# Column sums and modulation products around the layer norms of a two-layer diffusion trunk

### Which function is being tuned?

```python
sh1, sc1, g1, sh2, sc2, g2, sh3, sc3, g3 = jnp.split(mod, N_MOD, axis=-1)   # mod = silu(c) @ w_mod + b_mod
x = _layernorm(ALPHA * x + 0.5 * g1 * _swiglu(_modulate(x, sh1, sc1), w_gu[0], w_down[0]), ln_g[0], ln_b[0])
y, new_states = _token_mixer(_modulate(x, sh2, sc2), p, states)
x = _layernorm(ALPHA * x + g2 * y, ln_g[1], ln_b[1])
x = _layernorm(ALPHA * x + 0.5 * g3 * _swiglu(_modulate(x, sh3, sc3), w_gu[1], w_down[1]), ln_g[2], ln_b[2])

def _layernorm(x, g, b):
    mu = jnp.mean(x, -1, keepdims=True)
    var = jnp.mean(jnp.square(x - mu), -1, keepdims=True)
    return (x - mu) * lax.rsqrt(var + LN_EPS) * g + b
def _modulate(x, shift, scale):
    return x * (1 + scale) + shift
```

### What was edited?

The sums over blocks 0 to 6 are taken behind the last product of the stage, not ahead of it. The products of the three modulation units, one ahead of the last block's sums, one behind each broadcast, are all taken behind the second broadcast.

```diff
@@ layer_norm
                 if j == 0 or j == 2 and N_F2[l]:
                     pe.wait_ge(row_used, rows_until(l, "down" if j == 0 else "f2"))
-                gap(0)
+                sums(j)
                 pe.wait_ge(resid, 2 + KC * (j + 1) + passed(resid))
                 column(2, x[:, KC - 1, :], False).then_inc(ln_acc, 1)
                 pe.wait_ge(ln_sq, KC * (j + 1) + passed(ln_sq))
                 column(3, sq[(KC - 1) % 2], False).then_inc(ln_acc, 1)
                 pe.wait_ge(ln_mean, j + 1 + passed(ln_mean))
                 broadcast(4, 0)
-                gap(1)
                 pe.wait_ge(ln_rs, j + 1 + passed(ln_rs))
                 broadcast(5, 9)
-                gap(2)
+                for part in range(3):
+                    gap(part)
@@ ffn
-                each_unit(pe, first, U_DOWN - 1, down)
-                sums(2 * j)
-                down(lambda n: 0, first + U_DOWN - 1)
+                each_unit(pe, first, U_DOWN, down)
@@ out_proj
                 for k in range(2, U_OUT):
-                    if k == U_OUT - 1:
-                        sums(1)
                     u = u0 + k
                     unit_split(pe, l, u)
```

### Where does the old version spend its time?

How to read it: one execution, slowest core, us unless ns; L and a number is a source line. 1 busy time by engine, 2 the same in 40 slices (tenths; PEclk the granted TensorE clock), 3 DMA queues, 4 the chain that set the end, 5 groups by cost and what they waited for, 6 DMA issues and landing times.

```text
span 2311.2 us, 32352 instructions
## 1 busy us (share of the span) xinstructions
PE 2164.2 (94%) x12346; PEld 2064.7 (89%) x12346; DVE 1382.6 (60%) x2133; ACT 903.5 (39%) x1376; POOL 1177.2 (51%) x500
## 2 busy tenths in 40 slices
PE   4999998999998998999999999899998999999997
PEld 2899998889978998999989999898888889899997
DVE  4478776665664575785157879594657447645422
ACT  4433236433443526322263322633344443543222
POOL 5655566543333555655556555563324336465552
PEclk8999999999999999999999999999999999999999
DMA  7456674323232343664446668433232323344442
GB/s 279 146 199 198 217 234 137 119 82 92 89 93 79 91 124 138 200 200 155 128 130 199 200 195 288 164 118 93 73 99 86 99 73 113 107 145 124 123 123 69
DMA packets 95730, 324.68 MB, mean 140 GB/s; under 512 B 11120, under 2 KB 17392, under 8 KB 95088
## 3 DMA queue, kind: packets, MB, share of 16 engines
q1 hardware_dynamic: 88272, 313.06, 42.4%
q10 hardware_dynamic: 7328, 9.83, 1.3%
HBM read 318.65 MB, written 4.20 MB: 140 GB/s over the span
## 4 chain that ended last, share of the span: by engine, by line
PE 79%; DVE 10%; ACT 5%; issue 3%; DMA 2%; POOL 1%; SPq 0%; DVEq 0%; ACTq 0%; POOLq 0%
PE ps L715 20%; PE ps L717 20%; PE ps L716 20%; PE ps L865 2%; PE ps L866 2%; PE ps L867 2%; PE ps L916 2%; POOL wlo L682 1%; ACT x L1303 1%; PE ps L1151 1%; PE ps L1128 1%; DVE mprod L1811 1%; PE ps L1153 1%; PE ps L1152 1%; ACT whi L1227 1%
## 5 line engine op out<-in xcount | busy, mean ns | idle before, releaser
L682 POOL TENSOR_TENSOR wlo<-raw,whi 128x1024 fp32r<-128x1024 f32 (+2 forms) x496 | 1177.0, 2383 | 1096.6 <-ACT whi L1227 1071.1
L1227 ACT CAST whi<-raw 128x1024 fp32r<-128x1024 f32 (+1 forms) x496 | 511.7, 1036 | 843.6 <-DMA raw<-in_w_f 421.8
L715 PE MATMUL ps<-h_hi,whi 128*128 128x384 f32 x2176 | 738.2, 339 | 13.0 <-DVE vb L1832 5.1
L717 PE MATMUL ps<-h_hi,wlo 128*128 128x384 f32 x2176 | 731.6, 336 | 0.0
L716 PE MATMUL ps<-h_lo,whi 128*128 128x384 f32 x2176 | 731.5, 336 | 0.0
L715 PEld LDWEIGHTS ps<-h_hi,whi 128*128 128x128 f32 x2176 | 412.1, 189 | 20.1 <-POOL wlo L682 8.2
L716 PEld LDWEIGHTS ps<-h_lo,whi 128*128 128x128 f32 x2176 | 412.3, 189 | 1.0 <-issue 1.0
L717 PEld LDWEIGHTS ps<-h_hi,wlo 128*128 128x128 f32 x2176 | 411.7, 189 | 0.0
L1811 DVE SCALAR_TENSOR_TENSOR mprod<-mrow,ps 128x1024 f32<-128x1024 f32 x208 | 253.2, 1218 | 7.4
L715 PE MATMUL ps<-act_hi,whi 128*128 128x384 f32 x704 | 235.8, 335 | 3.6 <-DVE vb L1832 3.6
L717 PE MATMUL ps<-act_hi,wlo 128*128 128x384 f32 x704 | 235.2, 334 | 0.0
(11 more groups left out here) (303 smaller groups left out, 2664.7 us busy)
## 6 DMA issues: line engine op xcount, KB each, us to landing
raw<-in_w_f SPq DMA_DIRECT2D x192, 512.0 KB, 3.6
raw<-in_w_in SPq DMA_DIRECT2D x152, 512.0 KB, 3.6
mrow<-in_w_row SPq DMA_DIRECT2D x104, 512.0 KB, 4.5
raw<-in_w_down SPq DMA_DIRECT2D x64, 512.0 KB, 3.6
raw<-in_w_down SPq DMA_DIRECT2D x32, 384.0 KB, 3.2
raw<-in_w_branch SPq DMA_DIRECT2D x24, 512.0 KB, 3.5
raw<-in_w_mod SPq DMA_DIRECT2D x16, 512.0 KB, 6.4
raw<-in_w_out SPq DMA_DIRECT2D x16, 512.0 KB, 3.5
```

The costliest lines, as they stand in the source:

```text
L682: nc.gpsimd.tensor_tensor(wlo[s][:, 0:w], raw[s][:, 0:w], whi[s][:, 0:w].bitcast(F32), ALU.subtract).then_inc(w_split, 1)
L715: mm(out, hi_, xh[:, xc, :], start=start and n == 0, stop=False)
L717: last = mm(out, lo_, xh[:, xc, :], start=False, stop=stop and n == len(chunks) - 1)
L1227: act.copy(whi[s][:, 0:w], raw[s][:, 0:w]).then_inc(w_hi, 1)
```

### How long did it take before?

| what | value |
|---|---|
| median of 3 runs (range) | 2319.7 us (2313.07 to 2321.48) |
| profiled execution: own time; span | 2312.96 us; 2311.2 us |
| busy: TensorE matmul, weight load | 94%, 89% |
| busy: VectorE, GpSimd, ScalarE | 60%, 51%, 39% |
| chain that ended last: TensorE, VectorE, ScalarE | 79%, 10%, 5% |
| granted TensorE clock, mean | 0.978 |
| TensorE, L753 waiting for VectorE's sums (L1905), whole run | 5.2 us, 3 waits, longest 2.1 us |

### Faster or slower?

Slower: a run takes 0.54% more time than it did.

The changed kernel took 2327.34 us (median of 7 runs), the kernel before 2315.71 us in the runs beside it (7 runs, now with a lower median than the 2319.7 us of its first three). The ratio is 1.0054, with a 95% interval of 1.0038 to 1.0070: slower by about 12 us. One of the seven took 2756.49 us at a granted clock of 0.741, in a slower state that the ratio leaves out. The profiled execution took 2327.34 us with a span of 2325.6 us; that of the kernel before had a span of 2311.2 us, so the two traces differ by 14.4 us.

The account below looks back on a forecast made before the run. Around each norm TensorE was taken as busiest, waiting for norm statistics, modulated blocks and the fourth weight unit's low part. The norms' gains and losses summed to about plus 1.6 us on 2319.7; predicted 2319.0 us, within 2310.0 to 2327.0.

Parts of the forecast that it names:

- The forecast's own sum: All six norms: plus 1.5 us at first and third, 0.5 fourth, minus 0.5 second and fifth, 0.9 last; about 1.6.
- The mechanism that makes the kernel slower: Behind each norm's modulation products: first unit's buffer free 3.3 us later, its load late for ScalarE's rounding, second modulated block waiting.
- the gain of the sums: Ahead of the stage's last product: twelve column sums, 1.23 us, leave the path; in three norms also their wait for VectorE.
- 1.5 net: First norm: about 1.5 us lost through the late load and ScalarE's in-order work, after the gain.
- the forecast's 4.3: Load into the first unit's freed weight buffer: about 4.3 us needed, so landing near 356.4 in the first norm.
- The forecast's own way to slower: Five norms: late load delays each by 2.5 us net, since loads bunch, giving 2332 us; slower by over 0.5%: 0.06.

### Why was the prediction wrong?

The forecast was 2319.0 us, no change, within 2310.0 to 2327.0 us; measured were 2327.34 us, a ratio of 1.0054 to the kernel before. (The forecast's own sum, 1.6 us on top of 2319.7 us, gives 2321.3 us and not 2319.0.) The mechanism that makes the kernel slower stood in the forecast. The step that failed is the time at which the first weight set comes free: the forecast let the norm run through sooner than before, and so had the set too early and its price too low.

The main cause: the modulation products put behind the second broadcast give back the first unit's weight set late, and the fourth of the units that the first products behind the norm use at once is loaded into that set. With the kernel before left as it was and only the signal that frees the three sets sent later, the first at about 5.0 us after the stage's last product (it was 0.93 us), the run took 2332.14 us for 2315.45, 16.7 us more. With the change kept and only the first unit's products put back to their old place, it took 2307.25 us, 20 us less than the change.

What was right. That the freed set's load would reach ScalarE after its turn, and hold up the second modulated block and the fourth unit, is what happened: ScalarE's wait there was 3.25 us in the first norm. The price for a set that comes free at the forecast's time was nearly right too. Taken without the gain of the sums, the forecast had about 2.7 us for each of the five norms (1.5 net plus the 1.23 that the stage ahead of the norm was to gain), 13.7 in all, for a set free 5.3 us after the last product; with nothing moved and the set given back at 5.0 to 5.1 us, the norms lost 15.8 us. The sums were forecast to free the last product of 1.23 us in each of six stages and of waits of 5.2 us, 12.6 us in all. In the two traces the six stages ahead of the norms are together 13.9 us shorter, but this size is not firm: with the sums moved in the same way, three other traces have these stages 6.5, 10.4 and 16.3 us shorter, and the trace in which only the signal was moved has them 7.1 us longer.

What failed. The forecast had the multiplication by the reciprocal 1.6 us earlier in the first norm, at about 351.0 us, and the first modulation product right there; with 0.93 us for its unit's four products, and a last product that ends 1.23 us earlier than 347.85, the set is free 5.3 us after the last product. It came free at 8.3, 5.6, 8.1, 8.2 and 7.1 us. Measured from the stage's last product to the end of the 96 first products the five norms lost 6.7, 4.3, 5.8, 4.2 and 6.0 us, 27.0 together where 13.7 were forecast. With 13.9 us gained in the stages and 1.3 us lost behind the last stage's last product (0.3 in the forecast), this is the 14.4 us between the two traces. The 27.0 us fall into three parts, by the windows of the traces: 14.3 us of longer standstill inside the 96 products, 8.7 us by which these began later, and 4.0 us by which TensorE was longer busy with them.

- The standstill is TensorE's wait for the fourth unit. From the set's release to ScalarE's rounding it took 3.6 to 3.8 us. The five loads took 3.5 to 3.6 us from issue to landing, less than the forecast's 4.3, and less than the 4.5 to 4.8 us of the same loads in the kernel before. The forecast's own way to slower, 2.5 us net at each of five norms or 2332 us, has nearly the measured size, but its reason, that loads bunch, is not what the trace shows.
- The later start was not in the forecast. In all but the second norm the granted clock fell to 1.2 GHz before the second broadcast ended (mean 0.66 to 0.81 from the last product on, 1.00 in the kernel before): a modulation product of 0.40 us took 0.63 us, the six products of the second broadcast 1.65 us and not 0.83 to 0.93. In the second norm, where the clock held, the 96 products began as early as before. The clock is not all of it: VectorE's square of the mean, held beside GpSimd's low part, ended 0.4 to 1.1 us after the column sums that the next step also waits for, 3.2 us over the five norms (1.4 in the kernel before).
- Nor were the slower products. In four norms the clock was also lower in the 96 products than before, behind the standstill (0.85 to 0.92, for 0.91 to 1.00).

Of the clock in the norm it can be said that it is not needed for the loss: with the norm filled with repeated products, two norms ran at 1.00 to the second broadcast and still lost 5.1 and 4.4 us. With the first unit's products alone put back it fell all the same in four of the five norms (0.85 in the first), the 96 products began 6.2 us later in all, and yet they ended only 4.0 us later and the kernel was fast. The lower clock and the held square make the set later; how much of the 27.0 us is the share of each was not separated, and why the clock fell stays open.

The Trainium skill, page "TensorE: Matmul & The Clock Gate", section "Part 1: The HAM clock gate", says that the throttled state is the default and that activity releases it. The traces agree with this only in part: the clock up to the second broadcast was 1.00 where modulation products fill the five norms and 0.66 to 0.81 in four of them where these are gone, but it held at 1.00 in the second norm without them, and in the sixth norm, which never has any, it was 1.00 before and 0.70 in the changed kernel. The Trainium skill, page "SBUF — State Buffer", section "The DMA setup-cost knee", gives a fit from which a load of 512 KB would take 3.2 us, an estimate; the trace has 3.5 to 3.6 us from issue to landing for the five loads into the late sets.

### What carries over to other kernels?

A product that nobody waits for can still be on the path, by the buffer that it gives back. Before moving one, count the buffers in use behind it: here three units plus four that are used at once shared six sets, so the first must be used up early. Keep the product that frees the set needed next in front, and move only the others: that gave 2307.25 us, ratio 0.9963 (0.9947 to 0.9979), where moving all gave 1.0054. What moving the other two units adds is not shown: with the column sums moved alone the kernel took 2311.07 us, ratio 0.9987 (0.9970 to 1.0004), and the two intervals overlap. Whether a late unit would cost less if ScalarE took the next modulated block ahead of its rounding was not run.

### What did the runs show of the hardware?

The same 96 products took longer at a lower granted clock: TensorE was busy with them for 17.1 to 17.2 us at 1.00, for 18.5 to 18.8 us at 0.91 to 0.92, and for 21.0 us at 0.77. The length of TensorE's wait among them did not decide the clock: in three norms of the changed kernel with repeated products it stood still for 3.3 to 3.4 us and the clock was 1.00, in three norms of the kernel before it stood still for 0.0 to 0.3 us and the clock was 0.91. Repeated products did not always hold the clock: the same eight extra ones in each norm kept it at 1.00 up to the second broadcast in two norms, and it fell to 0.77 to 0.80 in three others; in those three the 96 products behind then ran at 1.00. Nor did the modulation products: with the column sums moved alone, and these products in their old places, it was 1.00 in two norms and 0.77 to 0.83 in three.

A small VectorE operation can be held by GpSimd. VectorE's square of the mean, 128x3 elements, took 0.16 us in the 18 norms of the six traces in which GpSimd ran nothing beside it. In 17 of the other 18 it took 0.68 to 1.98 us and ended 0.02 us after the low part that GpSimd was making; in the last it met only the end of one and took 0.16 us.
